# A planner that keeps ScalarE's activation table in place from the Ln of a norm to its Exp

## What was changed

The scheduler keeps a count of Lns that were planned and whose Exp was not. While it is not zero, ScalarE is given no operation that would need another table, neither for want of a better one nor for having waited over 3 us. The operations themselves are the same.

```diff
@@ -282,6 +282,7 @@
         table = None
         self.loads = 0
+        lock = 0
         gaps = []
@@ -359,6 +360,8 @@
                         if e == "act" and op.func in SETS and table not in SETS[op.func]:
+                            if lock:
+                                continue
                             if held is None:
                                 if t - op.ready > HOLD:
                                     pick = op
@@ -377,6 +380,7 @@
                     for e2 in op.engs:
                         pend[e2].remove(op)
+                    lock += (op.func == AF.Ln) - (op.func == AF.Exp)
                     op.eng = e
```

## The program it belongs to

```python
def rms_norm(x, g):
    y = x * lax.rsqrt(jnp.mean(x * x, axis=-1, keepdims=True) + EPS)
    return y * g

def trunk_layer(x, p, hist_a, hist_c, lw):
    x = x + 0.5 * rms_norm(swiglu(rms_norm(x, f1_pre), f1_wg, f1_wu, f1_wd), f1_post)
    z = rms_norm(x, m_pre) @ w_in                    # split over three groups
    y_a = a_b * depthwise_causal_conv(a_c * a_val)                       # 3 taps
    u, v = gelu(b_u), layer_norm(gelu(b_v))
    y_b = u * chunk_spatial_mix(v, b_ws, b_bias)
    y_c = silu(layer_norm(depthwise_causal_conv(c_val * sigmoid(c_gate)) + c_cb))  # 31 taps
    x = x + rms_norm(concat([y_a, y_b, y_c]) @ w_out, m_post)
    x = x + 0.5 * rms_norm(swiglu(rms_norm(x, f2_pre), f2_wg, f2_wu, f2_wd), f2_post)
    gate = sigmoid(rms_norm(x, e_pre) @ e_wg)
    return x + rms_norm(gate * (p @ e_wp), e_post)
```

## Baseline

| what | value |
|---|---|
| time, median of 3 runs | 2728.62 us |
| time of the profiled execution | 2728.12 us |
| its span, slowest core (all cores) | 2725.4 us (2715.8 to 2725.4) |
| mean granted TensorE clock, all cores | 0.984 to 0.986 of full speed |
| TensorE matmul busy | 2606.9 us (96%), 14611 instructions |
| VectorE / ScalarE / GpSimd busy | 1079.7 / 1034.1 / 548.8 us |
| activation table loads on ScalarE | 159, 1283 ns each, 204.0 us |
| TensorE waited for ScalarE, as the trace names it | 23.9 (SQS), 17.5 (R), 16.2 (SCR) us |

### Its profile

The page is one execution under the profiler, slowest core; times in us unless marked ns, Lnnn a source line. Parts: engine busy times, 40 slices in busy tenths (PEclk is TensorE's granted clock), DMA queues, the critical chain, the costliest instruction groups (busy, mean ns, idle before and its releaser), DMA issues.

```text
span 2725.4 us, 42948 instructions; the slowest of 8 cores (2715.8 to 2725.4 us)
## 1 busy us (share of the span) xinstructions
PE 2606.9 (96%) x14611; PEld 1436.1 (53%) x14848; DVE 1079.7 (40%) x2365; ACT 1034.1 (38%) x1858; POOL 548.8 (20%) x812
## 2 busy tenths in 40 slices
PE   6999999999899999999879999999989999999995
PEld 3676566666566656676534444444434444444442
DVE  2223664215621466421652136541164115652135
ACT  3113474126612356422741135631263124651135
POOL 0051212004305211200420411110052222030014
PEclk9999999999999999999989999999999999999998
DMA  8354323334245532333574443334343434324341
GB/s 160 62 88 87 59 49 63 73 64 81 54 75 84 91 59 45 71 69 65 101 171 78 77 90 52 58 62 77 63 76 64 81 68 81 63 47 78 65 75 62
DMA packets 50611, 203.74 MB, mean 75 GB/s; under 512 B 10304, under 2 KB 17760, under 8 KB 35520
## 3 DMA queue, kind: packets, MB, share of 16 engines
q0 software_dynamic: 32064, 178.81, 37.2%
q1 hardware_dynamic: 18336, 22.18, 2.7%
HBM read 371.12 MB, written 9.63 MB: 140 GB/s over the span
## 4 chain that ended last, share of the span: by engine, by line
PE 90%; ACT 3%; issue 3%; DVE 2%; DMA 2%; POOL 1%; SPq 0%; DVEq 0%; ACTq 0%; POOLq 0%
PE PS L610 90%; ACT L486 1%; ACT SCR L634 1%; DMA XT<-xT 1%; DVE SCR L652 1%; POOL XT L645 1%; DMA RING<-W 0%; DMA yT<-SCR 0%; ACT SQS L634 0%; ACT PS L634 0%; ACT R L634 0%; SPq L673 0%; DMA ysT<-SCR 0%; DVE R L652 0%; DVE SCR L645 0%
## 5 line engine op out<-in xcount | busy, mean ns | idle before, releaser
L610 PE MATMUL PS<-R,RING 128*128 128x512 bf16 (+2 forms) x8664 | 1600.2, 340 | 41.1 <-ACT SCR L634 15.2
L610 PEld LDWEIGHTS PS<-R,RING 128*128 128x128 bf16 x8800 | 863.5, 98 | 713.1 <-issue 62.0
L610 PE MATMUL PS<-HIDR,RING 128*128 128x512 bf16 (+2 forms) x4099 | 749.4, 337 | 4.9 <-issue 0.6
L634 ACT ACTIVATE SCR<-PS 128x512 f32<-128x512 f32 (+2 forms) x688 | 351.6, 519 | 998.2 <-PE PS L610 974.7
L645 DVE TENSOR_TENSOR HIDR<-SCR,PS 128x512 bf16<-128x512 f32 (+2 forms) x460 | 267.9, 584 | 902.6 <-PE PS L610 897.1
L610 PEld LDWEIGHTS PS<-HIDR,RING 128*128 128x128 bf16 x4160 | 406.3, 98 | 325.0 <-issue 3.2
L673 POOL DMA_DIRECT2D RING<-W x192 | 105.6, 550 | 1790.9 <-PE PS L610 1753.9
L634 ACT ACTIVATE SQS<-PS 128x512 bf16<-128x512 f32 (+2 forms) x240 | 123.9, 516 | 436.9 <-PE PS L610 436.0
L645 POOL TENSOR_TENSOR XT<-XT,SCR 128x512 f32<-128x512 f32 (+2 forms) x176 | 196.9, 1132 | 236.6 <-DVE SCR L652 194.5
L652 DVE SCALAR_TENSOR_TENSOR R<-XT,VECT,PS 128x512 bf16<-128x512 f32 (+2 forms) x312 | 179.0, 636 | 74.1 <-ACT PS L634 57.9
L486 ACT ACT_TABLE_LOAD x159 | 204.0, 1283 | 2.8
(11 more groups left out here) (90 smaller groups left out, 994.6 us busy)
## 6 DMA issues: line engine op xcount, KB each, us to landing
RING<-W POOLq DMA_DIRECT2D x116, 1024.0 KB, 8.8
RING<-W POOLq DMA_DIRECT2D x64, 704.0 KB, 6.0
XT<-xT SPq DMA_DIRECT2D x12, 512.0 KB, 8.8
RING<-W POOLq DMA_DIRECT2D x8, 768.0 KB, 6.5
yT<-SCR SPq DMA_DIRECT2D x24, 256.0 KB, 2.4
XT<-xT SPq DMA_DIRECT2D x8, 256.0 KB, 10.4
RING<-W POOLq DMA_DIRECT2D x4, 512.0 KB, 5.0
R<-xT SPq DMA_DIRECT2D x8, 256.0 KB, 8.0
```

The costliest lines, as they stand in the source:

```text
L610: S.add("pe", lambda e: e.matmul(out.build(), lhsT.build(), rhs.build(), start=start, stop=stop), r=[lhsT, rhs], w=[out], dur=max(n, 64) / ...
L634: return e.activation(out=out.build(), in_=in_.build(), func=func, **k2)
```

## Expected

TensorE was taken to bound the kernel, matmuls being about nine tenths of the chain of waits. One 3 us gain at the gate stage of each of two tiles' two layers, 4 x 3 = 12 us, gave 2717 us, range 2703 to 2728.

## On the chip

Change in run time: -0.73%.

The kernel with the change takes 2709 us (2708.97 and 2709.22; the comparison leaves out two executions in which four cores of one die ran at a lower clock), against 2729.07 us, the median of four runs of the kernel before beside it. The ratio is 0.9927 with a 95% interval of 0.9903 to 0.9951: 19.9 us less. The prediction was 2717 us, 2703 to 2728.

A forecast was written before the change was run, and what follows sets the result against it.

The forecast's parts named there:

- Where the time comes back: Stretches between stages where TensorE waits for a norm: only these shorten, no matmul gets faster; table loads there hold about 27 us.
- One cut norm at a gate stage: Last layer's gate stage: Exp some 3.6 us sooner, 3 us of it back in TensorE's idle times of 2.05 and 2.45 us.
- Not every norm gains: Other norms: many pairs already stand side by side, and in long feed-forward stages another subtile's matmuls hide the wait; no gain counted.
- The orders around it may give back or add a few microseconds: Operation orders around the gate-stage norms: planned anew, they were said to cost or gain a few microseconds.

## Afterwards

### Why the prediction was right, and where it was short

**The main cause.** At 17 norms the planner had put Tanhs or Gelus between Ln and Exp, with a table load on either side. Without them 34 loads of 1.283 us are gone (159 to 125), the Exp in the last layer starts 0.69 us after its Ln instead of 4.31, and all engines' lists, planned anew, take it up: the kernel takes 2709 us instead of 2729 (ratio 0.9927, 0.9903 to 0.9951). Of these norms 5 lie at the gate stages, the last of each layer, and 12 at the mixing stages between the two feed-forwards. Keeping the table only at the norms of the second feed-forward and the gate stages gained 10.1 us, keeping it only at the others 10.4 us, each mostly where its norms lie; within the noise the two together are the whole.

**Where the time comes back: half right.** The prediction had all of the gain come from TensorE's waits between stages and said that the change makes no matmul faster. In the traces of cores with complete records (medians of six cores each) TensorE's time without a matmul fell by 8.9 us, from 99.3 to 90.4, but its matmul time fell as much, by 9.2 us, from 2622.3 to 2613.1. The lower of its two clock levels, half of the other, was granted for 74.3 us instead of 88.1. These 13.8 us are worth at most 6.9 us of matmul time, an estimate from half the speed; where the other 2 us come from is open. Of the waits, on the slowest core, those for ScalarE's squares of the residual fell from 17.5 to 9.3 us and those for its SCR tiles from 16.2 to 8.9, while those for the same kind of tiles (R) from VectorE and GpSimd rose from 12.3 to 19.5 us.

**One cut norm at a gate stage: near in size, a little large, and not in the waits that were named.** The prediction said that an Exp 3.6 us earlier brings 3 us at each of four gate stages, 12 us, in two waits of 2.05 and 2.45 us that TensorE has behind it. TensorE's progress, the time by which it has started its n-th weight load, shows 1.8, 3.4, 2.1 and 2.3 us, 9.6 us in all (the first stage has two cut norms, the second includes the change of tile). In the last layer the way from Ln to the next stage's first matmul became 2.46 us shorter (19.20 to 16.74), but the two waits only went from 4.50 to 4.17 us together, and what holds them is now GpSimd (1.35 us) and VectorE (2.82 us). That the size came out near 3 us is thus in part luck: most of the time was won in other, shorter waits and in matmuls at the higher clock.

**"Not every norm gains" at the mixing stages: this was the step that failed.** The sum had no term for them, and the reason given, that another subtile's matmuls hide the wait in the long feed-forward stages, does not cover them. 12 of the 17 cut norms lie there, and the last three of four mixing stages won 1.3, 3.4 and 4.6 us, 9.3 us, as much as the gate stages. With 9.3 us too few there and 2.4 us too many at the gate stages, this is nearly all of the 8 us by which the prediction was too high. Among the mixing stages those of the second token tile, with two subtiles, won more than those of the first with three, whose first won nothing. That fewer subtiles leave TensorE less to hide a late norm behind is an argument from this; no run changed the number of subtiles, and the gate stages do not follow it (5.2 us in the first tile, 4.4 in the second).

**"The orders around it may give back or add a few microseconds": the wrong way to see it.** The replanning is a condition of the gain. With all 17 Exps moved right behind their Lns and the other engines in their old order the kernel took about 2727 us, 0.9989 of before: at the last gate stage VectorE, idle for 5.12 us, had two operations on Tanhs ahead of the norm's multiplications, which started 3.29 us after the Exp's result was ready. With VectorE's lists moved too it took 2720.0 us, and GpSimd was the one that held the norm back. The Trainium skill says on its page "PSUM — Partial Sum Buffer", section "Engine vs sequencer instructions", that the queues of ScalarE, VectorE and GpSimd are strictly first in, first out; the trace agrees for VectorE, by those 3.29 us.

**What stays open.** Some 11 us lie between the kernel with Exps and VectorE moved by hand (2720.0 us) and the change (2709 us). By TensorE's progress most of it lies at the gate stages, where the first won 0.8 us in all and the second 9.6; at the mixing stages it is 6.3 against 9.3. Moving GpSimd's adds and ScalarE's squares at four of the gate-stage norms did not close it (2721.7 us): in the last layer TensorE then waited 2.19 us instead of 0.80 for GpSimd's squares of the gate, which had fallen behind the adds. So which lists hold the rest is not shown. Nor is it shown how the gain divides between the earlier Exp and the ScalarE time that the loads took: pairs of loads put into the new plan cost 46.1 us behind the Exp and 50.6 us ahead of it, so both count there, but those orders had not been planned for the loads.

### What to carry to other kernels

When a dependent pair on one engine (Ln and Exp here) is so short that the second half is not yet ready when the engine comes free, a greedy planner fills the gap with whatever is ready. With a change of table on either side the gap of 0.1 us became one of 3.0 to 4.0 us at the 17 norms here. Forbid that switch in the planner, and let it plan all engines again; a patch of one engine's list moved the wait to the next engine's list, twice in a row. To find such pairs, look in ScalarE's timeline for a table load on both sides of one or two activations, and count them at every stage, not only at the one looked at.

### What the runs showed of the hardware that was not expected

A table load that the plan did not know of cost more than itself: 1.36 to 1.49 us of the kernel's time for each load of 1.283 us, over 34 loads. And a switch cost no more on ScalarE than the load: before the change, the Ln that started at 2665.45 took 0.60 us, its load started at 2666.07 and the next Tanh at 2667.36, which is 1.31 us from one activation's end to the next one's start, and 1.31 us is also the median over all 159 loads. The Trainium skill's page "ScalarE: Activation LUTs", section "What ACT_TABLE_LOAD costs", has the same 1283 ns for the load but adds a drain, 2.66 us for every switch; here the measurement decides.

TensorE's shorter waits came with a higher clock: beside the 8.9 us less without a matmul, the matmuls themselves took 9.2 us less, with the lower clock level granted for 74.3 us instead of 88.1. No run changed the clock by itself.
